# Column blocks of 512 and 32 instead of 416 in a feed-forward projection

### What does this kernel compute?

```python
def conv_ffn(h, conv_buf, w_ffn_in, conv_w, conv_b, w_ffn_out):
    L = h.shape[1]
    u, g = _split(h @ w_ffn_in, (D_FF, D_FF))
    up = jnp.concatenate([conv_buf.astype(u.dtype), u], axis=1)
    c = conv_b
    for j in range(CONV_W):
        c = c + conv_w[j] * up[:, j:j + L]
    y = (jax.nn.gelu(c, approximate=True) * g) @ w_ffn_out
    return y, up[:, L:]
```

### What was edited?

For 42 of the 44 weight tiles (all but the first two) the columns are cut in four blocks of 512, which are the prompt tokens, and one of 32, the sample tokens. The number of matmuls stays 24 per block and 120 per tile, and so does the order of blocks, banks and signals. ScalarE's reads and VectorE's multiplications follow the new cut: the last u block needs two reads instead of four, and the last g block one multiplication instead of two; block 3 of u now has a second small read for the kept columns.

```diff
-def project_block(pg, ws, h_hi, h_lo, bank, n, slot, b):
-
+def project_block(pg, ws, h_hi, h_lo, bank, n, slot, b, columns=None):
+
+    columns = columns or slice(b * TB, (b + 1) * TB)
     for k in range(KD):
-        last = pg.split_matmul(bank[:, :TB], ws.hi[slot][:, k], ws.lo[slot][:, k],
-                               h_hi[:, k, b * TB:(b + 1) * TB], h_lo[:, k, b * TB:(b + 1) * TB],
-                               k == 0, k == KD - 1)
+        last = pg.split_matmul(bank[:, :columns.stop - columns.start], ws.hi[slot][:, k], ws.lo[slot][:, k],
+                               h_hi[:, k, columns], h_lo[:, k, columns], k == 0, k == KD - 1)
     last.then_inc(ws.psum_full.sem, 1)
...
+        WIDE = 512
+
+        def cut(b):
+
+            return slice(b * WIDE, (b + 1) * WIDE) if b < NB - 1 else slice(SEQ, T)
...
             src = pg.bank[b % U_BANKS]
-            if b < NB - 1:
+            k = kept[:, one(j)].rearrange("p o c -> p (o c)")
+            if not isinstance(j, int) or j > 0:
+                if b < NB - 1:
+                    last = nc.scalar.activation(up[:, 2 + b * WIDE:2 + (b + 1) * WIDE], src[:], ACT.Copy)
+                    if b == NB - 2:
+                        last = nc.scalar.activation(k[:, 0:2], src[:, WIDE - 2:], ACT.Copy)
+                else:
+                    smp_u = src[:, :NS].rearrange("p (s c) -> p s c", s=NSEQ)
+                    nc.scalar.activation(sample_cols(up, 2 + SEQ, SLEN, 2), smp_u, ACT.Copy)
+                    last = nc.scalar.activation(k[:, 2:].rearrange("p (s c) -> p s c", s=NSEQ), smp_u[:, :, SLEN - 2:], ACT.Copy)
+                last.then_inc(S["u_read"].sem, 1)
+            elif b < NB - 1:
                 nc.scalar.activation(up[:, 2 + b * TB:2 + (b + 1) * TB], src[:, :TB], ACT.Copy).then_inc(S["u_read"].sem, 1)
...
                         g = pg.bank[G_BANK0 + b]
...
+                        if isinstance(n, int) and n == 1:
+                            cols = slice(b * TB, min((b + 1) * TB, SEQ))
+                            last = v.tensor_tensor(conv[:, cols], conv[:, cols], g[:, :cols.stop - cols.start], ALU.mult)
+                            if b == NB - 1:
+                                last = v.tensor_tensor(smp[:], smp[:], g[:, TAIL:TB], ALU.mult)
+                        elif b < NB - 1:
+                            last = v.tensor_tensor(conv[:, cut(b)], conv[:, cut(b)], g[:], ALU.mult)
+                        else:
+                            last = v.tensor_tensor(smp[:], smp[:], g[:, :NS], ALU.mult)
                         last.then_inc(S["g_read"].sem, 1)
...
-                    project_block(pg, ws, h_hi, h_lo, bank, n, slot, b)
+                    project_block(pg, ws, h_hi, h_lo, bank, n, slot, b, cut(b))
```

More of the change, by code:

```diff
@@ L1806, in read_u @@
                 nc.scalar.activation(sample_cols(up, 2 + SEQ, SLEN, 2), smp_u, ACT.Copy)
-                k = kept[:, one(j)].rearrange("p o c -> p (o c)")
                 nc.scalar.activation(k[:, 0:2], src[:, TAIL - 2:TAIL], ACT.Copy)
```

### What does the profiler show before the change?

One profiled execution on the slowest core, in us unless ns is written; L12 is line 12 of the kernel. 1 busy time (PEld: TensorE's weight loads), 2 busy tenths in 40 slices (PEclk: granted clock), 3 DMA queues, 4 the chain that ended last, 5 costly groups with the idle time before them and its releaser, 6 DMA issues. The chain is left out here.

```text
span 3172.5 us, 42035 instructions
## 1 busy us (share of the span) xinstructions
PE 2961.5 (93%) x15950; PEld 2839.4 (89%) x15950; DVE 1265.0 (40%) x1738; ACT 932.6 (29%) x1669; POOL 338.6 (11%) x349
## 2 busy tenths in 40 slices
PE   4899998999999959989769999999999998999997
PEld 3899997888888859989659999999999998999997
DVE  6200003666666643246682222222222223544453
ACT  4211112444444432245441111111111112443432
POOL 5100001111111012212250000000000000110100
PEclk8999999999999969999879999999999999999998
DMA  3121212333322264545621101110111014543442
GB/s 137 55 73 68 72 68 88 94 89 94 90 87 87 80 218 157 169 153 195 220 81 54 53 27 53 53 47 33 53 53 45 35 53 148 185 152 123 142 146 82
DMA packets 202416, 310.44 MB, mean 98 GB/s; under 512 B 20512, under 2 KB 175712, under 8 KB 199520
## 3 DMA queue, kind: packets, MB, share of 16 engines
q1 hardware_dynamic: 202352, 309.61, 29.3%
HBM read 213.36 MB, written 97.34 MB: 98 GB/s over the span
## 5 line engine op out<-in xcount | busy, mean ns | idle before, releaser
L130 PE MATMUL bank<-h_hi_ffn,w_hi_sb 128*128 128x416 f32 x1760 | 624.4, 355 | 21.3 <-POOL h_lo_ffn L246 17.3
L131 PE MATMUL bank<-h_hi_ffn,w_lo_sb 128*128 128x416 f32 x1760 | 623.2, 354 | 0.0
L132 PE MATMUL bank<-h_lo_ffn,w_hi_sb 128*128 128x416 f32 x1760 | 621.2, 353 | 0.0
L130 PE MATMUL bank<-h_hi_sb,w_hi_sb 128*128 128x416 f32 x1400 | 512.5, 366 | 16.1 <-POOL h_lo_sb L246 15.5
L132 PE MATMUL bank<-h_lo_sb,w_hi_sb 128*128 128x416 f32 x1400 | 494.7, 353 | 0.0
L131 PE MATMUL bank<-h_hi_sb,w_lo_sb 128*128 128x416 f32 x1400 | 493.2, 352 | 0.0
L130 PEld LDWEIGHTS bank<-h_hi_ffn,w_hi_sb 128*128 128x128 f32 x1760 | 336.7, 191 | 27.3 <-issue 24.8
L132 PEld LDWEIGHTS bank<-h_lo_ffn,w_hi_sb 128*128 128x128 f32 x1760 | 333.6, 190 | 4.7
L131 PEld LDWEIGHTS bank<-h_hi_ffn,w_lo_sb 128*128 128x128 f32 x1760 | 333.0, 189 | 0.8
L130 PE MATMUL bank<-src_hi_out,w_hi_sb 128*128 128x416 f32 x880 | 310.7, 353 | 13.3 <-DVE src_lo_out L1643 12.6
L132 PE MATMUL bank<-src_lo_out,w_hi_sb 128*128 128x416 f32 x880 | 311.3, 354 | 0.0
(11 more groups left out here) (274 smaller groups left out, 3938.1 us busy)
## 6 DMA issues: line engine op xcount, KB each, us to landing
z<-z_stage_sb SPq DMA_DIRECT2D x175, 208.0 KB, 1.9
w_raw_sb<-w_ffn_out SPq DMA_DIRECT2D x60, 512.0 KB, 3.5
src_raw_out<-act SPq DMA_DIRECT2D x55, 416.0 KB, 4.2
w_raw_sb<-w_ffn_in SPq DMA_DIRECT2D x44, 512.0 KB, 5.1
act<-x_ffn SPq DMA_DIRECT2D x22, 1024.0 KB, 4.1
w_raw_sb<-w_in SPq DMA_DIRECT2D x35, 512.0 KB, 3.9
gates_mrg<-z SPq DMA_DIRECT2D x80, 208.0 KB, 2.5
w_raw_sb<-w_out SPq DMA_DIRECT2D x25, 512.0 KB, 3.5
```

What stands on the lines that cost most here:

```text
L130: pe.matmul(out, w_hi, x_hi, start=first, stop=False)
L131: pe.matmul(out, w_lo, x_hi, start=False, stop=False)
L132: return pe.matmul(out, w_hi, x_lo, start=False, stop=last)
```

### How fast was the old version?

| | us |
|---|---|
| median of 3 runs | 3175.62 (3174.82 to 3178.31) |
| span of the profiled execution | 3172.5 |
| TensorE matmul busy | 2961.5 (93%) |
| TensorE weight load busy | 2839.4 (89%) |
| VectorE busy | 1265.0 (40%) |
| ScalarE busy | 932.6 (29%) |
| GpSimd busy | 338.6 (11%) |

### Faster or slower?

The edit cost 3.7% of the run time.

The kernel after takes 3292.94 us (median of 4 runs, 3291.26 to 3293.31) against 3176.14 us before on the same occasions: ratio 1.0368, 95% interval 1.0355 to 1.038. That is 116.8 us slower, and above the predicted range of 3190 to 3275 us. The profiled execution took 3291.26 us, with a span of 3289.5 us. The matmuls of this phase now start between 1602.1 and 2752.4 us, so the last start moved from 2634.3 to 2752.4 us: the whole difference arises here.

What follows compares the result with a forecast made beforehand. The prediction took TensorE to bound the kernel: per tile 96 x 215.3 + 24 x 111 = 23.33 us against 22.64 us, 0.69 us more, times 42 = 29 us. It forecast 3206 us, range 3190 to 3275.

Steps and rivals of the forecast that it cites:

- TensorE sets the pace: First feed-forward projection: TensorE busy for all of 100 us at full clock, 530 matmuls, one every 188.7 ns.
- VectorE and ScalarE off the path: Same stretch: both save a fixed part or two per tile, off the path; busy shares 24% and 14%.
- a short matmul costs 111 ns: 32-column blocks: 24 matmuls per tile bound by weights, 111 ns each, though they stream only 13 ns.
- a full load of 187 ns: 32-column blocks: each short matmul pays a whole weight load, 77 us more in sum (3282); no chance of its own given.
- a quick one of 60 ns: 32-column blocks: rounded operands load in say 60 ns, tile 22.1 us, kernel about 3153 us; chance of faster 0.08.
- a 416-column matmul waits for its weight load: Kernel before, full clock: 416 columns stream 173.3 ns but wait for loads of 187 to 190 ns.
- The clock was named as a risk: Thin stretch of 2.7 us per tile may drop the clock, each drop costing microseconds; no chance of its own given.
- 29 us forecast: Whole change, 42 weight tiles: 0.69 us more per tile on TensorE, times 42.
- the 512-column term: Wide blocks, per tile: 96 matmuls at 215.3 ns each, streaming 213.3 ns, longer than the load.
- the 416-column term: Kernel before, per tile: 120 matmuls at 188.7 ns each, 22.64 us.

### Why the change made the kernel slower, and where the prediction missed

The main cause is the short block of 32 columns. In a row of such matmuls each waits until its 128 weight columns are read in, and starts 112 ns after the one ahead, where the same 32 columns cost about 14 ns as the tail of a wider matmul (0.445 ns a column). With half of the weight columns the distance was 58 ns; with 192 data columns instead of 32 it was still 111 ns. Only the second of each row started 27 ns behind the first; that its load had run behind the long matmul ahead would fit, but no run tests it. So the 24 of a row take 2.60 us, and in 42 weight tiles 109 us. The Trainium skill, "TensorE: Matmul & The Clock Gate", section "LDWEIGHTS (loading the stationary operand)", gives a weight load as its columns over 1.2 GHz, by which 107 ns for 128 columns and 53 ns for 64 are an estimate; the runs come out about 5 ns above both, with 112 and 58 ns between starts.

The sum of what was measured, against 116.8 us:

- short matmuls added: 42 x 2.596 us = +109.0 us
- 96 matmuls of 512 columns in place of 120 of 416: 42 x (96 x 231.0 - 120 x 189.3 ns) = -22.7 us
- granted clock at half for 3.4 us in 20 places: +31 us (with 21 of 24 short matmuls left out, 30.6 us went beside their own time; with the short matmuls spread among long ones, and all work kept, the kernel took 26.6 us less, though the spread pairs cost 1.8 us more than the rows and the phase began 2.3 us later)

Together 117 us. Leaving out 21 of the 24 short matmuls per tile brought the kernel to 3163.81 us, 0.42% faster than before. But that kernel lacks most of the 32 sample columns' work, so it is no gain of wide matmuls: by the measured line 32 columns less are 42 x 24 x 14 ns = 14 us less.

Point by point:

- That TensorE sets the pace, and that the change adds as many matmuls as it had, with VectorE and ScalarE off the path: right. TensorE was busy 100% of the time in the middle of the phase before and after, with 21% and 13% for VectorE and ScalarE after.
- That a short matmul costs 111 ns, read from the plain float32 matmuls of the sample phase: right, 111.7 ns, but for the second of each row with 27 ns; a row took 2.60 us where 24 x 111 ns had been put in. The rivals to it, a full load of 187 ns or a quick one of 60 ns, both failed.
- That a 416-column matmul waits for its weight load, and that a 512-column one would therefore cost only 2 ns over its stream, 215.3 ns: wrong, and the largest miss. It was taken from the load records of 187 ns that ended just as the next matmul began. With blocks narrowed in the kernel before, matmuls of 256 columns started every 117 ns with the same load records of 187 ns beside them, so these records overlap and bind nothing. A rounded matmul at the 2.4 GHz level passes 0.445 ns per column and 3 ns per matmul at every width from 256 to 512, within 1.3 ns. So 512 columns cost 231.0 ns, and the 15.7 ns missing from each are 42 x 96 x 15.7 ns = 63 us. The plain float32 matmuls that the figure of 215.3 leaned on pass a column in two cycles, 1.2 columns per ns; they showed the 3 ns, but could not show a limit near 2.25 columns per ns.
- The Trainium skill, "TensorE: Matmul & The Clock Gate", section "Back-to-back issue gap", gives 2.5 ns over the columns at 2.4 GHz for the isolated case, by which 216 ns for 512 columns is an estimate. The plain float32 matmuls, 0.43 us for 1,024 cycles, agree with it; these rounded ones, 231 ns, do not, and the measurement decides.
- The clock was named as a risk and left out of the sum: that was the second step that failed. It did fall, behind rows of 24 short matmuls (2.6 us), 20 times in the phase. While it was at half, 512-column matmuls started 427 ns apart instead of 231; eight of them in one stretch are 1.6 us lost, 31 us in all. With rows of 1.4 us (half the weight columns), or with single short matmuls among long ones, none of the 20 falls was left.

29 us forecast, 63 us from the size of the 512-column term, 3 us less because the 416-column term was 189.3 and not 188.7 ns, 3 us less because a row of short ones took 2.60 us and not 2.66, and 31 us from the clock make 117 us: the direction held, the time was outside the range. With either of the two large misses alone the kernel would have been inside it (estimates from the same terms: about 3268 us with the 512-column term put right, 3236 us with the clock). The top of the range, 3275 us, also lay below the 3282 us that the prediction itself gave for a short matmul with a full load of 187 ns.

What stays open is why rounded matmuls pass 2.25 columns per ns at a granted 2.4 GHz. The number of weight columns loaded beside them is not the reason, since half of them changed 1.3 ns at most; no run had no load at all. At 1.2 GHz the loss is absent (347 ns for 416 columns, 427 for 512, which are exactly their cycles). Nothing else was tried on it. Open too is why the clock fell behind 20 of the 42 rows of short matmuls and not behind the others.

### What carries over to other kernels?

Price a matmul by the distance between starts, never by its record or its load's record, and get that distance for the same data type at two widths before changing the cut; here 0.445 ns per column and 3 ns per matmul meant that wider blocks could win next to nothing. A block narrower than about 245 columns (an estimate, where that line crosses 112 ns; 256 columns took 117 ns and 192 took 111) pays for its 128 weight columns instead, so here an even cut beat wide blocks with a thin remainder. If thin matmuls can't be avoided, keep them from standing in a row: spread among long ones they still cost 110 ns each, but the clock stayed up, and the kernel took 26.6 us less than with them in a row.

### What did the runs show of the hardware that was not expected?

- Rounded float32 matmuls pass a column in 0.445 ns at the full granted clock, not 0.417, while plain float32 ones keep to their cycles and 3 ns (0.43 us for the 1,024 cycles of 512 columns), and at half clock both keep to their cycles (427 ns for 512 rounded columns, 853 ns for 512 plain ones).
- Weight loads with records of 187 ns follow each other every 112 ns, and those of 64 weight columns, with records of 138 ns, every 58 ns.
- The clock fell for only 3.4 us at a time, although TensorE had no idle time in that part of the phase: a row of 24 short matmuls (2.6 us) stood ahead of each of the 20 falls, and three kernels without such rows had none of them.
